# Modulation vectors of a decoder trunk: sums on VectorE from whole rows in place of column-tile matmuls

## The edit

The vectors' weights are loaded as whole rows (four slots, two rows of 1024 for each partition in a slot), each vector right behind one of the six input projections, in the order 2, 3, 4, 5, then 0 and 1 of the next layer. VectorE adds them up: eight steps over 1024 elements for each vector, each `row * c + sum`, in `parts`. TensorE then adds over the partitions, for a gate by `ones`, for a column vector by eight column tiles with 32 columns of ones, after which ScalarE copies the rows to `vrows` and two matmuls with one-hot columns turn them to columns. The steps of the vectors among the heads and behind the output projection go. For layer 0, constants and `x` are loaded first, and vectors 0 and 1 are made by TensorE alone with column tiles. The transposes of `x` for the next layer move to the end of the layer before.

```diff
-INPUT_AT = (0, 1, 2, 3, 4, 5)
-GATES_AT = (6, 9, 13, 17)
-BRANCH_AT, WO_AT, SHARED_AT = 18, 20, 26
-ADA_AT = (None, None, (7, 8), (10, 11), (12, 14), (15, 16))
-NEXT_AT = 22
+INPUT_AT = (0, 3, 6, 9, 12, 15)
+VECTORS = (2, 3, 4, 5, 0, 1)
+VECTOR_AT = ((1, 2), (4, 5), (7, 8), (10, 11), (13, 14), (16, 17))
+GATES_AT = (18, 19, 20, 21)
+BRANCH_AT, WO_AT, SHARED_AT = 22, 24, 26
...
@@ SyncE
+            sp.dma_start(cst[:, :], consts).then_inc(const_in, 16)
+            sp.dma_start(xs[:, :, :], x[0].rearrange("(t p) d -> p t d", p=P)).then_inc(x_in, 16)
             for h in range(4):
                 slot = slot_of(h - AHEAD)
                 for i in range(2):
-                    load(slot + i, 0, ada[0][:, 4 * i:4 * i + 4, h * 512:h * 512 + 512], 4)
-            sp.dma_start(cst[:, :], consts).then_inc(const_in, 16)
-            sp.dma_start(xs[:, :, :], x[0].rearrange("(t p) d -> p t d", p=P)).then_inc(x_in, 16)
+                    a = h % 2 * 4 + 2 * i
+                    load(slot + i, 0, ada[0][:, a:a + 2, h // 2 * D:h // 2 * D + D], 2)
...
                 for i, col in enumerate((2 * BW, FF_COL + NH + 2 * BW, FF_COL + NH, FF_COL + NH + BW, 0, BW)):
                     columns(INPUT_AT[i], win[l], col)
-                for h in range(2 * NH):
-                    if h % 4 == 0:
-                        columns(GATES_AT[h // 4], win[l], FF_COL + NH + 3 * BW + BW * (h // 4))
-                    if h < len(ADA_STEPS) and ADA_STEPS[h][1] == "sum":
-                        vector_half(ADA_STEPS[h][0], ADA_STEPS[h][2])
+                    of = l if VECTORS[i] > 1 else (l + 1) % DEPTH
+                    for half in range(2):
+                        columns(VECTOR_AT[i][half], ada[of], VECTORS[i] * D, D, KT // 2, half * KT // 2)
+                for g in range(4):
+                    columns(GATES_AT[g], win[l], FF_COL + NH + 3 * BW + BW * g)
...
-                for h in range(4):
-                    columns(NEXT_AT + h, ada[(l + 1) % DEPTH], h * 512)
@@ TensorE
+            def vector_blocks(dst, lhsT, row, start, stop):
+                for r in range(2):
+                    for j in range(4):
+                        m = mm(dst[32 * j:32 * j + 32, r * P:r * P + P], lhsT, row[:, 4 * r + j:D:KT], start and r == 0, stop,
+                               tile_position=(0, 32 * j), skip_group_check=True)
+                return m
+            def gate_reduced(v):
+                for half in range(2):
+                    m = mm(ps[6 + half][:, :], ones, parts[v % 2][:, half * 512:half * 512 + 512])
+                m.then_inc(red_ready, 1)
+            def column_reduced(dst, copies):
+                pe.wait_ge(vrows_copied, copies + 1)
+                for r in range(2):
+                    m = mm(dst[:, 2 * P + 4 * r:2 * P + 4 * r + 4], vrows[:, r * P:r * P + P], ident[:, 0:P:32])
+                    if freed and r == 0:
+                        free(m)
+                m.then_inc(red_ready, 1)
...
+            for tt in range(TT):
+                transpose_x(0, tt, tt + 1)
+            pe.wait_ge(csrep_ready, 1)
+            for v in (0, 1):
+                first_rows(v)          # 8 vector_blocks with csrep, one for each row in its slots
+            for v in (0, 1):
+                column_reduced(ps[v], v)
...
+                def summed(k):
+                    pe.wait_ge(sum_step, sum_steps(l, k + 1))
+                    v = VECTORS[k]
+                    if v in GATES:
+                        pe.wait_ge(red_used, reductions(l, k))
+                        gate_reduced(v)
+                    else:
+                        pe.wait_ge(red_used, reductions(l, k - (v in (1, 4))))
+                        vector_blocks(ps[6 + (v in (1, 4))], ones[:, 0:32], parts[v % 2][:, :], True, True).then_inc(vrows_ready, 1)
...
                 for i in range(6):
...
+                        if half and i in (2, 3):
+                            columns_of(i - 1)
...
+                    if i < 3:
+                        summed(i)
...
                     if i == 4:
                         forget_sums()
+                        summed(3)
+                summed(4)
...
+                columns_of(4)
+                summed(5)
...
                 for h in range(2 * NH + 2):
...
-                    if h < len(ADA_STEPS):
-                        vector_step(h)
...
-                for h in range(4):
-                    landed(NEXT_AT + h)
-                    vector_sums(NEXT_AT + h, 2 + h)
-                pe.wait_ge(parts_act, l * 4 + 8)
...
-                        for v in (0, 1):
-                            next_reduced(v)
...
+                for tt in range(TT):
+                    transpose_x(0, tt, l * 4 + 5 + tt)
@@ VectorE
+            def half_summed(v, half, n, gens, steps, fresh):
+                a = parts[v % 2][:, :]
+                w = static_view(n, KT // 2)
+                for t in range(KT // 2):
+                    slot = slot_of(n) + t // 2
+                    if t % 2 == 0:
+                        dve.wait_ge(ring_full[slot], (gens[t // 2] + 1) * 16)
+                    c = csT[:, half * KT // 2 + t:half * KT // 2 + t + 1]
+                    if fresh and half == 0 and t == 0:
+                        V.tensor_scalar(a, w[:, t, :], c, None, ALU.mult).then_inc(sum_step, 1)
+                    else:
+                        V.scalar_tensor_tensor(a, w[:, t, :], c, a, ALU.mult, ALU.add).then_inc(sum_step, 1)
+                    dve.wait_ge(sum_step, steps + half * KT // 2 + t + 1)
+                    if t % 2:
+                        dve.sem_inc(ring_free[slot], 1)
...
                 modulate(0)
+                vector(0)
+                vector(1)
+                vector_used(0)
+                vector(2)
                 for a in range(2):
+                    if a:
+                        vector_used(1)
+                        vector(3)
+                        vector_used(2)
                     for tt in range(TT):                   # rotary
...
                 V.tensor_tensor(nlogf[:, :, :], zneg[:, :, :], softp[:, :, :], ALU.add).then_inc(nlogf_ready, 1)
+                vector(4)
+                vector_used(3)
+                vector(5)
                 dve.wait_ge(cum_ready, l + 1)
...
+                vector_used(4)
```

More of the change, by code:

```diff
@@ L30, with reductions, sum_steps, rows_of @@
 STATIC_AT = -2 * STATIC_LOADS % SLOTS
-INPUT_AT = (0, 1, 2, 3, 4, 5)
-GATES_AT = (6, 9, 13, 17)
-BRANCH_AT, WO_AT, SHARED_AT = 18, 20, 26
-ADA_AT = (None, None, (7, 8), (10, 11), (12, 14), (15, 16))
-NEXT_AT = 22
-GATES = (2, 5)
[L41 to L55, removed]
+INPUT_AT = (0, 3, 6, 9, 12, 15)
[3 more added lines that the diff above has]
+BRANCH_AT, WO_AT, SHARED_AT = 22, 24, 26
+GATES = (2, 5)
+COLUMNS = tuple(k for k, v in enumerate(VECTORS) if v not in GATES)
+SUM_STEPS = len(VECTORS) * KT
+def reductions(l, k=0):
+    return 2 + l * len(VECTORS) + k
+def sum_steps(l, k):
+    return l * SUM_STEPS + k * KT
+def rows_of(l, k):
+    return 2 + l * len(COLUMNS) + COLUMNS.index(k)
 ALPHA = float((2 * DEPTH) ** 0.25)
@@ L188, in decoder @@
         rope_tmp = wide[:, 5 * D:].rearrange("p (i n) -> p i n", i=4)
+        csrep = small[:, 0:KT * 32].rearrange("p (t m) -> p t m", t=KT)
+        vrows = small[:, 2048:2304]
         merge_tmp = small[:, 0:D].rearrange("p (i n) -> p i n", i=4)
@@ L191, in decoder @@
         csT = sb("csT", [P, KT])
-        csrep = sb("csrep", [P, KT, 32])
         modc = sb("modc", [P, 4, KT])
@@ L295, in decoder @@
         cs_ready, csrep_ready = sem("cs_ready"), sem("csrep_ready")
-        zero_parts, ada_ready, parts_act, parts_dve = sem("zero_parts"), sem("ada_ready"), sem("parts_act"), sem("parts_dve")
+        zero_parts, sum_step = sem("zero_parts"), sem("sum_step")
+        vrows_ready, vrows_copied = sem("vrows_ready"), sem("vrows_copied")
         red_ready, red_used = sem("red_ready"), sem("red_used")
@@ L377, in _, with columns @@
                 base = sp.value_load(passi[0:1, 0:1], min_val=0, max_val=4 * (DEPTH - 1))
-                def columns(n, w, col, width=512, count=KT):
+                def columns(n, w, col, width=512, count=KT, first=0):
                     for i in range(2):
-                        tiles = slice(i * count // 2, (i + 1) * count // 2)
+                        tiles = slice(first + i * count // 2, first + (i + 1) * count // 2)
                         slot = slot_of(n) + i
@@ L391, in pair @@
                         load(slot, expert_gen(slot, q, l, rnd), ex_d[l, o, 2 * q + e], 2)
-                def vector_half(v, half):
-                    columns(ADA_AT[v][half], ada[l], v * D + half * 512)
                 for i, col in enumerate((2 * BW, FF_COL + NH + 2 * BW, FF_COL + NH, FF_COL + NH + BW, 0, BW)):
                     columns(INPUT_AT[i], win[l], col)
-                for h in range(2 * NH):
-                    if h % 4 == 0:
-                        columns(GATES_AT[h // 4], win[l], FF_COL + NH + 3 * BW + BW * (h // 4))
```

(123 more changed lines are left out.)

8 lines of the change are left out of this document (removed).

## The program it belongs to

```python
def reference(x, c, w_ada, b_ada, w_in, ...):
    cs = jax.nn.silu(c)
    for l in range(DEPTH):                       # 2 layers
        mod = cs @ w_ada[l] + b_ada[l]           # (1024) @ (1024 x 6144)
        sh1, sc1, g1, sh2, sc2, g2 = split(mod, 6)
        u = x * (1.0 + sc1) + sh1
        y = token_mixer(u, ...)                  # projections, two attentions, gates, output projection
        x = layer_norm(DN_ALPHA * x + (1.0 + g1) * y, ...)
        u = x * (1.0 + sc2) + sh2
        y = moe(u, ...)                          # 64 experts, top 8, and a shared one
        x = layer_norm(DN_ALPHA * x + (1.0 + g2) * y, ...)
    return x
```

## The kernel as it stood

| | before |
|---|---|
| median of three runs | 1800.98 us |
| profiled execution, its own time | 1797.02 us |
| its span in the profile | 1795.3 us |
| TensorE matmuls busy (PE) | 1715.7 us, 96% |
| VectorE busy (DVE) | 537.4 us, 30% |
| ScalarE busy (ACT) | 436.7 us, 24% |
| DMA, mean over the span | 535.18 MB, 298 GB/s |
| share of PE in the chain that ended last | 93% |

### Profiler output for the unedited kernel

How to read it: one execution, slowest core, us unless ns; L and a number is a source line. 1 busy time by engine, 2 the same in 40 slices (tenths; PEclk the granted TensorE clock), 3 DMA queues, 4 the chain that set the end, 5 groups by cost and what they waited for, 6 DMA issues and landing times.

```text
span 1795.3 us, 24843 instructions
## 1 busy us (share of the span) xinstructions
PE 1715.7 (96%) x9086; PEld 950.7 (53%) x9152; DVE 537.4 (30%) x1130; ACT 436.7 (24%) x909; POOL 45.3 (3%) x49
## 2 busy tenths in 40 slices
PE   5999999989999999999979999998999999999995
PEld 3476775744444444444435777766444444444442
DVE  0013333422332332323332133234322332332325
ACT  1003230222222222222220222221222222222222
POOL 2000000200000000000010000001000000000000
PEclk7999999899999999999989989998999999999998
DMA  9833663769999999999774248364999999999990
GB/s 337 309 134 132 244 235 107 315 255 376 391 386 379 382 392 377 384 377 392 282 241 141 94 163 309 121 265 174 386 377 381 397 379 377 382 394 378 384 373 23
DMA packets 116102, 535.18 MB, mean 298 GB/s; under 512 B 8928, under 2 KB 8976, under 8 KB 66128
## 3 DMA queue, kind: packets, MB, share of 16 engines
q1 hardware_dynamic: 114096, 529.54, 75.0%
q0 software_dynamic: 1952, 4.93, 0.9%
HBM read 533.39 MB, written 1.05 MB: 298 GB/s over the span
## 4 chain that ended last, share of the span: by engine, by line
PE 93%; DVE 3%; issue 1%; DMA 1%; ACT 1%; SPq 1%; DVEq 0%; PEldq 0%; ACTq 0%
PE ps L481 91%; PE ps L856 1%; DMA ring<-in_w_ada 1%; PE ps L676 1%; SPq L364 1%; DVE mid L1261 0%; PE ps L858 0%; PE ps L549 0%; DVE wide L1183 0%; ACT mid L903 0%; DVE wide L1171 0%; ACT wide L903 0%; PE ps L883 0%; DVE wide L1169 0%; DVE bst L1173 0%
## 5 line engine op out<-in xcount | busy, mean ns | idle before, releaser
L481 PE MATMUL ps<-ring,mid 128*64 128x512 f32 (+1 forms) x2208 | 520.8, 593 | 7.8 <-DVE mid L1288 3.9
L481 PEld LDWEIGHTS ps<-ring,mid 128*64 128x64 f32 (+1 forms) x2208 | 176.0, 141 | 330.3 <-issue 328.6
L481 PE MATMUL ps<-ring,small 128*64 128x512 f32 x1024 | 233.8, 598 | 0.0
L481 PEld LDWEIGHTS ps<-mid,wide 128*128 128x128 bf16 x1632 | 183.3, 145 | 75.3 <-issue 54.7
L481 PE MATMUL ps<-uT,ring 128*128 128x256 f32 (+1 forms) x1024 | 218.5, 373 | 0.5 <-ACT wide L903 0.5
L481 PE MATMUL ps<-mid,wide 128*128 128x256 bf16 x1632 | 206.2, 277 | 7.9 <-DVE mid L1278 5.6
L481 PEld LDWEIGHTS ps<-uT,ring 128*128 128x128 f32 x1024 | 183.8, 203 | 30.2 <-issue 8.1
L481 PE MATMUL ps<-wide,small 128*128 128x512 bf16 x726 | 178.4, 378 | 6.9 <-ACT wide L903 3.1
L903 ACT ACTIVATE wide<-ps,wslot 128x512 bf16<-128x512 f32 x128 | 87.9, 687 | 279.4 <-PE ps L481 279.4
L903 ACT ACTIVATE small<-ps 128x256 f32<-128x256 f32 (+2 forms) x160 | 64.9, 406 | 351.8 <-PE ps L481 290.5
L1315 DVE SCALAR_TENSOR_TENSOR wide<-ps,wslot,wide 128x512 f32<-128x512 f32 x128 | 96.1, 751 | 165.8 <-ACT wide L903 165.8
(11 more groups left out here) (144 smaller groups left out, 954.3 us busy)
## 6 DMA issues: line engine op xcount, KB each, us to landing
ring<-in_w_exp_gate SPq DMA_DIRECT2D x128, 1024.0 KB, 8.5
ring<-in_w_exp_up SPq DMA_DIRECT2D x128, 1024.0 KB, 10.5
ring<-in_w_exp_down SPq DMA_DIRECT2D x128, 1024.0 KB, 7.5
ring<-in_w_ada SPq DMA_DIRECT2D x56, 1024.0 KB, 8.0
ring<-in_w_in SPq DMA_DIRECT2D x40, 1024.0 KB, 13.6
ring<-in_w_o SPq DMA_DIRECT2D x8, 1024.0 KB, 13.4
ring<-in_w_br_fox SPq DMA_DIRECT2D x4, 1024.0 KB, 14.9
ring<-in_w_br_dil SPq DMA_DIRECT2D x4, 1024.0 KB, 6.7
```

The lines of the kernel that those rows point to most:

```text
L481: return nc.tensor.matmul(dst, lhsT, rhs, start=start, stop=stop, **kw)
```

## A guess before measuring

TensorE was taken to bound the kernel where the change acts: -54 us (attention) - 23 (behind the output projection) + 14 (layer 1) + 1 (layer 0) = -62 us, so 1739 us, range 1718 to 1768 us.

## On the chip

The edit saved 2.4% of the run time.

The changed kernel took 1754.44 us (median of four runs, 1750.07 to 1760.29) against 1799.76 us for the kernel before in the same rounds: a ratio of 0.9757, 95% interval 0.9718 to 0.9795. That is 45 us less between the medians, and 2.4% by the ratio; 62 us were forecast.

The account below looks back on a forecast made before the run.

Parts of the forecast that it names:

- Attention loses 27.0 us per layer: Attention, each layer: eight half sums, two column reductions and two gate vectors leave TensorE, 15.4 + 7.5 + 4.1 = 27.0 us.
- The work behind the output projection loses 14.6 us, 11.6 of them real: Behind the output projection: next layer's sums (7.07 us) and two reductions (about 7.5) go; 11.6 counted, as they partly filled waits.
- A column vector costs TensorE 2 us: Added TensorE work: 16 narrow column-tile instructions and four with full weights per column vector, 2 us each, 8 us per layer.
- VectorE keeps up: VectorE's sums: 1.22 us per 1024-element step, about 10 us per vector, under the 17 us its data and a projection's take.
- The feared way, in which projections and sums take turns: Ring partly freed by VectorE: twelve vectors at 9.8 us laid bare, 1842 us; chance of slower by over 0.5%: 0.04.
- In layer 0 the loads set the pace, so attention starts only 1 us later: Layer 0 projections: 36 MB of loads take 102 us against TensorE's 92 and hide its additions; attention about 1 us later.
- The first projection starts 6 us earlier because x is loaded first: Start of layer 0: projection and vector loads start about 6 us earlier, since x no longer comes behind the first vectors.
- Layer 1 pays 14 us up to attention: Layer 1 ahead of attention: TensorE's added vector work costs 14 us, including 2 us of waits.

## Afterwards

### Why the prediction was right in direction and 17 us too high in gain

The main cause of the 45 us is that TensorE, which bounds attention, no longer does the vectors' sums and one-column reductions there. With that work alone left out of the kernel before, it took 1750.2 us in place of 1798.3, 48 us less. What else went, the next layer's vectors behind the output projection, is worth 16 us by itself (1781.8 us with it alone left out, though 3.6 us of that fell in attention of layer 1, where the clock was higher). Against the two together stands what the new way costs TensorE at the start, in the projections and at the turn of the layer. In the traces the two attentions are 45.9 us shorter and the stretches from the branches to the first tokens gathered for the experts 19.2; the stretches up to each layer's first scores grow by 25.7 and the experts by 2.7, which leaves 36.7 us between the two profiled spans.

- *Attention loses 27.0 us per layer.* Mechanism right, size too high. By the traces it lost 21.1 and 24.8 us. With less matmul work between heads TensorE waits 1.9 us per layer for ScalarE to empty the gates' bank, in eight waits of 0.24 us, and one column reduction of 0.5 us falls within attention. The clock moved too: its granted mean over layer 0's attention was 0.97 before and 0.95 after, and in layer 1 it was 0.93 and then 0.95, which is the order of the two gains.
- *The work behind the output projection loses 14.6 us, 11.6 of them real.* Nearly right: 9.2 and 10.0 us. Part of the rest is the wait of 2.55 us and one of 1.59 us for ScalarE's modulation that the old sums had filled, and in layer 0 the same first 128 matmuls of the branches took 29.6 us in place of 27.9.
- *A column vector costs TensorE 2 us.* Near: 16 narrow instructions in 1.11 us and four with full weights in 0.51 us, 1.6 us. A gate costs 1.9 to 2.0 us. Together 9.8 us per layer within the projections, where the sum had 12.
- *VectorE keeps up.* Right. A step took 1.285 us, not 1.22. With the steps cut from 1024 elements to 8 the kernel took 1755.4 us, the same as the changed kernel's 1754.4. The feared way, in which projections and sums take turns, did not appear: the only wait of PE within the projections of both layers is 0.23 us at the first gate of layer 1.
- *In layer 0 the loads set the pace, so attention starts only 1 us later.* This step failed, with the largest miss: the first scores came 11.8 us later. Its sum doesn't come out either: 102 us of loads in place of 92 of TensorE, begun 6 us earlier, make at least 4 us later and not 1. From 60 to 120 us the loads ran at 383 to 398 GB/s, and TensorE never waited for them once the projections had begun (VectorE did, for 3.6 us). The 36 loads did take about as long as forecast, but they had a head start: SyncE issued the first two from 18.1 us on, 28 us before the first projection, and had issued the last four by 116.9 us, 32 us before the first scores (the changed kernel, SyncE's timeline):

```profile
18.14 10.99 SPq L368 DMA_DIRECT2D ring<-in_w_in  x2
...
110.03 6.83 SPq L368 DMA_DIRECT2D ring<-in_w_ada  x4
```

  TensorE set the pace, so its added work isn't hidden: projections to scores took 102.4 us in place of 92.2, with 9.8 us of additions and, at the lower clock, 1.9 us more for the first 32 matmuls, less small waits that went. That the forecast load time was also 102 us is chance. With each gate reduction done five times this stretch grew by a further 14.0 us, all that was put in, and the kernel by 32 us.
- *The first projection starts 6 us earlier because x is loaded first.* Failed too: it started 1.6 us later, at 46.3 us. With x first, the vectors' weights land last, at 37.6 us, and then everything that hangs on them stands bare: two reductions, a copy between them, a load of ScalarE's function tables and the modulation, with 4.96 us of wait for ScalarE at its end. In a run with the constants and x loaded last, and the transposes of x put behind the two reductions to suit, TensorE took up the last of the weights at 26.6 us and began the first projection at 37.2 us. The 9 us brought nothing there, as the first vector's 4 KB bias then held VectorE until 50.2 us; that run took 1761.6 us. Only with the biases brought ahead as well did the scores start 4.1 us earlier (144.6 us) than in the changed kernel, at 1748.5 us for the whole. Against the changed kernel's 1754.4 that is not clear of the noise, as the intervals overlap; against 1761.6 it is.
- *Layer 1 pays 14 us up to attention.* The sum came out, 13.9 us, its parts didn't: 10.2 us lie between the first projection and the first scores, and 3.8 between the transposes of x and the first projection. Of the 10.2, 9.8 are the additions; the first 32 matmuls took 16.89 us and the next 32 took 13.90, at a granted clock of 0.83 from 904 to 922 us, and some of that the kernel before paid too (56.84 us for all 128, against 55.17 in layer 0). The timeline of PE there, in the changed kernel:

```profile
898.67 1.97 PE L536 MATMUL ps<-cst,xs 128*128 128x128 f32 x8 [0.74 <-DVE xs L1234]
904.20 16.89 PE L477 MATMUL ps<-ring,uT 128*128 128x512 f32 x32 [3.55 <-issue]
```

and in the kernel before:

```profile
915.05 1.97 PE L549 MATMUL ps<-cst,xs 128*128 128x128 f32 x8 [0.74 <-DVE xs L1184]
916.82 56.84 PE L481 MATMUL ps<-ring,uT 128*128 128x512 f32 x128
```

The transposes now end one turn of the layer loop and the projections begin the next, and between the two PE stands for 3.55 us with nothing to wait for in the profile. In the kernel before the turn fell into the wait for the norm. That the turn of the loop is the cause was read from the traces and not tested.

The misses add up: over the profiled pair the stretch up to layer 0's first scores is 10.8 us worse than forecast, attention 8.1, the work behind the output projection 4.0, and the experts 2.7, and the front of layer 1 0.1 us better, in all 25.5 us of the 62.2 forecast, which leaves the 36.7 us between the spans. Between the medians it was 45 us. The 8 us by which these differ lie within the spread of single runs (1750.07 to 1760.29 us after) and are not explained further.

The table load stood in the bare chain ahead of layer 0's first projection, with 1.28 us:

```profile
41.63 1.28 ACT L908 ACT_TABLE_LOAD   x1 [0.96 <-DVE modc L1070]
42.93 4.29 ACT L908 ACTIVATE uT<-ps,modc 128x128 f32<-128x128 f32 x12
```

The Trainium skill, "ScalarE: Activation LUTs", section "What ACT_TABLE_LOAD costs", gives about 1283 ns for the load itself, and the trace agrees with its 1.28 us.

### What to carry to other kernels

Work taken off the engine that bounds a stretch comes off the time nearly in full (48 of 54 us in attention), and work added to it in another stretch is paid in full as well (14.0 us of 14 put in at the gates). Where the work taken off had also filled waits, about half came off (16 of 29 us behind the output projection). Before you call added work hidden by loads, ask when the loads are issued as well as how long they take: a ring that is filled ahead gives them a head start, here of 28 us. Whichever of several loads comes last, ask what chain of small steps hangs on it, and put last the one with the short chain; here that brought the first projection 9.1 us forward. When an early phase is pulled forward, look for the small transfers that the next engine needs: a 4 KB bias issued late took all of it back.

### What the runs showed of the hardware

- A DMA of 4 KB issued by GpSimd took 10.3 us to land in the run with the constants and x loaded last, where DMA moved 385 GB/s from 40 to 50 us; the median of the eight such transfers in the changed kernel is 4.8 us. The Trainium skill, "DMA: Bandwidth & Descriptors", section "Latency and other measured facts", names about 2 us as a DMA's fixed cost and says that it is smaller under a lighter load. This run shows five times that for so small a transfer behind 1 MB loads, and the measurement decides.
- VectorE read 4 KB of each partition out of the ring for every step, for 118 us in all, while DMA filled the ring at up to 398 GB/s, and neither showed it: steps took 1277 to 1287 ns throughout, as two of the norm's three steps of that size do (1284 and 1285 ns; the third takes 1225), and with the steps cut to 8 elements DMA moved 379, 398 and 399 GB/s in the three windows from 60 to 120 us, against 383, 398 and 398.
